# Two-layer encoder trunk: one weight slot used once, a query tile inside the attention loop, both heads' meta columns in one block, and the last expert group behind the round count

**Trace summary.** The page is one execution under the profiler, slowest core; times in us unless marked ns, Lnnn a source line. Parts: engine busy times, 40 slices in busy tenths (PEclk is TensorE's granted clock), DMA queues, the critical chain, the costliest instruction groups (busy, mean ns, idle before and its releaser), DMA issues.

```text
span 755.1 us, 11041 instructions
## 1 busy us (share of the span) xinstructions
PE 644.7 (85%) x4720; PEld 396.1 (52%) x4720; DVE 252.6 (33%) x586; ACT 173.9 (23%) x358; POOL 60.5 (8%) x43
## 2 busy tenths in 40 slices
PE   3999998997999999599769997997899786676683
PEld 3796997355566473274224344666656363243231
DVE  5355435123132333023214477923213221211213
ACT  5653350032200010010005236823111010000002
POOL 4222260000000000000001530000000000000000
PEclk9999999997999999699989998999799998898878
DMA  9760345991999999999995413069899999999991
GB/s 302 274 221 1 117 128 168 372 419 60 406 422 400 422 421 421 420 420 421 420 398 212 168 30 139 1 205 423 335 421 420 420 421 421 421 420 421 419 398 67
DMA packets 46043, 233.93 MB, mean 310 GB/s; under 512 B 4464, under 2 KB 4720, under 8 KB 23456
## 3 DMA queue, kind: packets, MB, share of 16 engines
q1 hardware_dynamic: 45152, 232.34, 76.9%
q0 software_dynamic: 832, 0.76, 0.7%
HBM read 232.02 MB, written 1.05 MB: 309 GB/s over the span
## 4 chain that ended last, share of the span: by engine, by line
PE 64%; SPq 16%; DMA 12%; DVE 4%; issue 2%; ACT 2%; DVEq 0%; ACTq 0%
SPq L376 10%; PE bank L1768 9%; SPq L379 6%; PE bank L1832 6%; PE bank L1856 5%; PE bank L1805 5%; PE bank L1465 5%; PE bank L1466 4%; PE bank L1467 4%; PE bank L1819 4%; DMA ring<-in_moe_w_down 4%; PE bank L1674 4%; DMA rows<-in_moe_w_down 4%; PE bank L1920 4%; DMA ring<-in_moe_w_up 3%
## 5 line engine op out<-in xcount | busy, mean ns | idle before, releaser
L1768 PE MATMUL bank<-ring,hnT 128*32 128x256 f32 (+1 forms) x1576 | 135.8, 447 | 38.8 <-DMA ring<-in_moe_w_gate 20.9
L1768 PEld LDWEIGHTS bank<-ring,hnT 128*32 128x32 f32 x1576 | 66.7, 124 | 91.1 <-issue 29.3
L1856 PE MATMUL bank<-moe_scratch 128*128 128x512 f32 (+1 forms) x160 | 78.5, 615 | 1.7 <-ACT moe_scratch L770 1.6
L1225 DVE TENSOR_TENSOR h<-bank,h 128x512 f32<-128x512 f32 (+1 forms) x80 | 55.1, 689 | 46.1 <-PE bank L1856 46.1
L1805 PE MATMUL bank<-ring,moe_scratch 128*32 128x512 f32 x472 | 61.2, 622 | 6.6 <-DMA ring<-in_moe_w_down 4.2
L1832 PE MATMUL bank<-sel,hn 128*128 128x256 f32 x240 | 59.1, 405 | 0.0
L1832 PEld LDWEIGHTS bank<-sel,hn 128*128 128x128 f32 x240 | 58.0, 337 | 0.0
L1247 DVE TENSOR_TENSOR moe_scratch<-moe_scratch,bank 128x256 f32<-128x256 f32 x16 | 6.7, 421 | 146.2 <-ACT moe_scratch L764 146.2
L1465 PE MATMUL bank<-hnT_hi,mix_hi 128*128 128x272 f32 x160 | 47.2, 295 | 2.6 <-DVE scratch L1070 1.7
L1856 PEld LDWEIGHTS bank<-moe_scratch 128*128 128x128 f32 (+1 forms) x160 | 22.2, 169 | 51.6 <-issue 42.3
L764 ACT ACTIVATE moe_scratch<-bank 128x256 f32<-128x256 f32 x16 | 6.2, 384 | 184.0 <-PE bank L1768 184.0
(11 more groups left out here) (300 smaller groups left out, 888.5 us busy)
## 6 DMA issues: line engine op xcount, KB each, us to landing
ring<-in_moe_w_down SPq DMA_DIRECT2D x59, 1024.0 KB, 26.0
ring<-in_moe_w_gate SPq DMA_DIRECT2D x48, 1024.0 KB, 23.0
ring<-in_moe_w_up SPq DMA_DIRECT2D x44, 1024.0 KB, 23.2
ring<-in_sc_w_in SPq DMA_DIRECT2D x12, 1024.0 KB, 12.3
tail<-in_moe_w_up SPq DMA_DIRECT2D x10, 1024.0 KB, 26.4
tail<-in_moe_w_gate SPq DMA_DIRECT2D x7, 1024.0 KB, 22.2
ring<-in_moe_w_gate SPq DMA_DIRECT2D x13, 512.0 KB, 8.3
ring<-in_moe_w_up SPq DMA_DIRECT2D x13, 512.0 KB, 8.9
```

What stands on the lines that cost most here:

```text
L1225: nc.vector.tensor_tensor(hh, B[[7, 4][k % 2]][0:n, :], hh, ALU.add).then_inc(sem(f"h_added{l}"), 1)
L1768: return mm(bank[at, :], xT[:, c, mine], right, start=(c == 0), stop=(c == KC - 1))
L1856: mm(B[[7, 4][k % 2]][0:m, :], selgT[:, TILE_AT[t]:TILE_AT[t] + m], y[:, half, :], start=True, stop=True).then_inc(sem(f"sc_ps{l}"), 1)
```

**Old kernel.**

- median of 3 runs: 759.37 us (755.58 to 759.63)
- profiled execution: 756.89 us, its span 755.1 us
- busy: PE, DVE, ACT, POOL: 644.7 (85%), 252.6 (33%), 173.9 (23%), 60.5 (8%) us
- DMA, mean over the span: 310 GB/s, 233.93 MB
- DMA, slices inside the expert stages: 420 to 422 GB/s
- chain that ended last: PE 64%, SPq 16%, DMA 12%, DVE 4%, issue 2%, ACT 2%

**Reference program.**

```python
def reference(x, meta_tokens, ...):            # x (1, 256, 1024), meta (16, 1024)
    h = concat([meta, x], axis=1)               # 272 tokens
    for i in range(2):
        hn = rms_norm(h, norm_mix[i])
        if i % 2 == 0:
            h = h + conv_gla_mixer(hn, ...)     # short conv + gated linear attention
        else:
            h = h[:, 16:] + gqa_axial_mixer(hn, ...)   # no meta queries, meta keys stay
        h = h + hierarchical_moe(rms_norm(h, norm_ffn[i]), ...)
    return rms_norm(h, norm_final)

def gqa_axial_mixer(h, ...):                    # 16 query heads, 4 key/value heads of 64
    u = h @ w_in                                # 1024 -> 1024 + 2 * 256
    q = apply_rope(rms_norm(q, q_norm), cos, sin)
    k = apply_rope(rms_norm(k, k_norm), cos, sin)
    s = einsum('bqhgd,bkhd->bhgqk', q_blk, k) * 64 ** -0.5   # 272 keys, 16 of them meta
    return einsum('bhgqk,bkhd->bqhgd', softmax(s), v) @ w_out

def hierarchical_moe(h, ...):                   # 32 experts of 1024 x 256, top 2 of one group
    for e in range(32):
        he = silu(xt @ w_gate[e]) * (xt @ w_up[e])
        out = out + gates[:, e:e+1] * (he @ w_down[e])
```

**Patch.** Five things. (1) A nineteenth (layer 0) and twentieth (layer 1) slot, `ONCE`, in the memory of `moe_scratch` that later holds the gates, activations and outputs of a group. It takes unit 0 and is not loaded again; the other units move up by one in the ring. Unit 0 is issued late: after the meta tokens' output projection in layer 0, and after the last projection of the mixer in layer 1. (2) The last query tile is projected in two halves inside the first two head pairs, into bank 7, copied out to `q_raw`, and its statistics, rotation and transposes fall into pairs 1 and 2. Its square root on ScalarE now stands between two sets of exponentials. (3) For the odd head of a pair the key columns are read with the meta keys behind the others, so the meta probabilities of both heads lie side by side: two products turn them instead of four, and one block product with a block `vm` adds both heads' meta values instead of two. (4) Vector and Scalar load the round count and branch ahead of their last group of experts. (5) A further copy of the meta keys' transposes, by ScalarE.

```diff
+    ONCE = 19
+    def slot_of(l, i):
+        return RING_ORDER[l][(i - 1) % RING[l]] if i else ONCE
...
-        slots.append(rows[:, 2 * D:4 * D])
+        slots += [rows[:, 2 * D:4 * D], moe_scratch[:, ONCE_AT:ONCE_AT + UNIT]]
...
-        kT1 = carve(KVH, T)
+        kT1 = carve(KVH, T + NM)
+        side_by_side = probs[:, :, :].rearrange("p (s o) n -> p s (o n)", o=2)
...
                 wait_mix_read(sp, 1, NMIX[1] - 1)
-                for i in range(16, 19):
+                for i in (0, 17, 18, 19):
                     unit(1, i)
...
-                for i in range(first, NU):
-                    if i == first or stage_of(i - first) != stage_of(i - first - 1):
+                for i in range(first + 1, NU):
+                    if i == first + 1 or stage_of(i - first) != stage_of(i - first - 1):
                         sp.wait_ge(sem(f"stage_done{l}"), stage_of(i - first) + 1)
...
-                one_round(0)
+                all_but_last(0)
                 act.wait_ge(sem("rounds_known"), l + 1)
                 more = act.value_load(more_rounds[0:1, l:l + 1], min_val=0, max_val=ROUNDS - 1)
                 with act.If(more > 0):
                     with act.Fori(0, more) as r:
-                        one_round(r + 1)
+                        groups(r, (NQ - 1,))
+                        all_but_last(r + 1)
+                groups(more, (NQ - 1,))
...
-                one_round(0, True)
+                all_but_last(0, True)
                 dve.wait_ge(sem("rounds_known"), l + 1)
                 more = dve.value_load(more_rounds[0:1, l:l + 1], min_val=0, max_val=ROUNDS - 1)
...
+                last_group(more)
...
+            def last_query():
+                act.wait_ge(sem("proj_ps"), PROJ["q2"] + 2)
+                nc.scalar.activation(q_raw, B[7][:, :].rearrange("p (h d) -> p h d", h=8), ACT.Copy).then_inc(sem("parts"), 1)
+                act.wait_ge(sem("parts"), 4)
+                act.wait_ge(sem("head_var"), 6)
+                nc.scalar.activation(qsq[:, :, :], q_raw, ACT.Square).then_inc(sem("q_sq"), 1)
...
             qT_out(1)
-            for p in range(8):
-                if p:
-                    oT_out(p - 1)
+            exps(1, 0)
+            exps(1, 1)
+            last_query()
+            pT_out(0)
+            for p in range(1, 8):
+                oT_out(p - 1)
                 if p < 7:
                     exps(p + 1, 0)
                 pT_out(p)
                 if p < 7:
                     exps(p + 1, 1)
+                if p == 1:
+                    head_root(7, 40, 48)
...
-                for i in range(2):
-                    for o in range(2):
-                        last = mm(B[6][32 * o:32 * o + 32, i * P:(i + 1) * P], probs[:, 4 * (p % 2) + 2 * i + o, 0:32], ident, start=True, stop=True)
+                if p == 2:
+                    pe.wait_ge(sem("qT_dve"), 3)
+                for i in range(2):
+                    last = mm(B[6][0:2 * NM, i * P:(i + 1) * P], side_by_side[:, 2 * (p % 2) + i, SEQ:SEQ + 2 * NM], ident, start=True, stop=True)
...
-                for o in range(2):
-                    last = mm(B[7][64 * o:64 * o + 64, 0:2 * P], vm[:, o, hv], pTm[:, p % 2, :], start=False, stop=True)
+                last = mm(B[7][:, 0:2 * P], vm[0:2 * NM, p // 2, :], pTm[0:2 * NM, p % 2, :], start=False, stop=True, skip_group_check=True)
...
-            q_transposes(0)
+            q_transposes(0, 0)
+            q_transposes(0, 1)
             att_scores(0, 0)
             att_scores(0, 1)
-            q_transposes(1)
-            for p in range(8):
+            query_tile(2, 2, B[7], (0,))
+            q_transposes(1, 0)
+            att_scores(1, 0)
+            att_scores(1, 1)
+            query_tile(2, 2, B[7], (1,))
+            turn_probs(0)
+            for p in range(1, 8):
                 if p < 7:
                     att_scores(p + 1, 0)
-                if p:
-                    att_values(p - 1)
+                att_values(p - 1)
                 if p < 7:
                     att_scores(p + 1, 1)
+                if p == 2:
+                    pe.wait_ge(sem("pTm_ev"), 2)
+                    q_transposes(1, 1)
                 turn_probs(p)
```

More of the change, by code:

```diff
@@ L81, in down_stage @@
         return gate_up_stages(q)[-1] + 1
+    def slot_of(l, i):
+        return RING_ORDER[l][(i - 1) % RING[l]] if i else ONCE
     def last_user(l, slot):
-        return max(i for i in range(NU) if RING_ORDER[l][i % RING[l]] == slot)
+        return max(i for i in range(NU) if slot_of(l, i) == slot)
     def landed(stage):
@@ L150, in build_program @@
         turns.close()
+        ONCE_AT = 3 * 8 * SLOTS + T + 3 * F + 2 * W - UNIT
         moe_scratch = sb("moe_scratch", [P, KC * T + UNIT])
@@ L213, in build_program @@
         vs = carve(3, KVH * HD)
-        vm = carve(2, KVH * HD)
+        vm = carve(KVH, 2 * HD)
         rope_a = carve(QH // 2, HD)
@@ L228, in build_program @@
         hstat = carve(4, 48)
+        q_raw = slots[HOME + 1][:, UNIT - W:UNIT].rearrange("p (h d) -> p h d", h=8)
         spent[0] = 0
@@ L367, in unit @@
                 kind, e, half = UNITS[i]
-                dst = slots[RING_ORDER[l][i % RING[l]]]
+                dst = slots[slot_of(l, i)]
                 if kind == "gu":
@@ L383, in first_units0 @@
                 sp.wait_ge(sem("proj_ps"), PROJ["ac"] + 4)
-                for i in (6, 7):
+                for i in (7, 8):
                     unit(0, i)
                 sp.wait_ge(sem("proj_ps"), PROJ["ab"] + 4)
-                for i in (8, 9, 0, 1):
+                for i in (9, 10, 1, 2):
                     unit(0, i)
@@ L391, in first_units0 @@
                 sp.wait_ge(sem("ya_ready"), 4)
-                for i in (2, 3, 4, 5, 14, 15, 16, 17):
+                for i in (3, 4, 5, 6, 15, 16, 17, 18):
                     unit(0, i)
-                for i in (10, 11, 12, 13):
-                    if i % 2 == 0:
-                        wait_mix_read(sp, 0, NMIX[0] - 2 + (i - 10) // 2)
+                wait_mix_read(sp, 0, NMIX[0] - 2)
+                for i in (11, 12):
+                    unit(0, i)
+                sp.wait_ge(sem("out_meta"), 2)
+                unit(0, 0)
+                wait_mix_read(sp, 0, NMIX[0] - 1)
+                for i in (13, 14):
                     unit(0, i)
@@ L401, in first_units1 @@
                 sp.wait_ge(sem("rstd_att"), 1)
-                unit(1, 0)
+                unit(1, 1)
                 wait_mix_read(sp, 1, 2)
-                for i in range(1, 4):
+                for i in range(2, 5):
                     unit(1, i)
                 sp.wait_ge(sem("oT_ps"), 8)
-                for i in range(4, 12):
+                for i in range(5, 13):
                     unit(1, i)
                 wait_mix_read(sp, 1, NMIX[1] - 2)
-                for i in range(12, 16):
+                for i in range(13, 17):
                     unit(1, i)
                 wait_mix_read(sp, 1, NMIX[1] - 1)
-                for i in range(16, 19):
+                for i in (0, 17, 18, 19):
                     unit(1, i)
@@ L438, in rest_of_units @@
                                 sp.wait_ge(sem(f"stage_done{l}"), (r + 1) * NSTAGE)
-                            elif i >= first and (i == first or stage_of(i - first) != stage_of(i - first - 1)):
+                                sp.wait_ge(sem(f"h_added{l}"), (r + 1) * NQ * 2 * len(NORM_TILES[1 + 2 * l]))
+                            elif i > first and (i == first + 1 or stage_of(i - first) != stage_of(i - first - 1)):
                                 sp.wait_ge(sem(f"stage_done{l}"), (r + 1) * NSTAGE + stage_of(i - first) + 1)
@@ L755, in x_out, with groups @@
                         last.then_inc(sem(f"x_act{l}"), 1)
-                def one_round(r):
+                def groups(r, some):
                     base = r * NQ
-                    x_first(r, 0)
-                    x_first(r, 1)
-                    for q in range(NQ):
+                    for q in some:
                         act.wait_ge(sem(f"stage_done{l}"), r * NSTAGE + gate_up_stages(q)[-1] + 1)
@@ L772, in one_round, with all_but_last @@
                             x_first(r, 2)
-                one_round(0)
+                def all_but_last(r):
+                    x_first(r, 0)
+                    x_first(r, 1)
+                    groups(r, range(NQ - 1))
+                all_but_last(0)
                 act.wait_ge(sem("rounds_known"), l + 1)
@@ L820, in k_squares @@
                     act.wait_ge(sem("pool_step"), 6)
-                    nc.scalar.activation(vm[0:n, 0, :], bank[0:n, 256:512], ACT.Copy, scale=stats[0:n, 2, 3, 0:1]).then_inc(sem("kv_raw"), 1)
+                    nc.scalar.activation(vm[0:n, :, 0:HD], bank[0:n, 256:512].rearrange("p (h d) -> p h d", h=KVH), ACT.Copy, scale=stats[0:n, 2, 3, 0:1]).then_inc(sem("kv_raw"), 1)
                 head_root(nth, KVH * t, KVH * t + KVH, n)
@@ L838, in _ @@
             q_squares(0, 0)
```

(100 more changed lines are left out.)

23 lines of the change are left out of this document (10 added, 13 removed).

**Estimate beforehand.** It took expert stages as bound by weight loads, the attention by TensorE. 2.7 + 0.5 + 1.5 + 1.0 = 5.7 us off 759.37, set slightly lower at 752.8 us because the profiled execution beat the median; range 748.5 to 756.8.

**Outcome.** New time over old: 0.9969, so close to no change.

| | before | after |
|---|---|---|
| median of 20 runs | 757.68 us (755.48 to 760.14) | 755.86 us (753.17 to 757.25) |
| ratio to before | | 0.9969, 95% interval 0.9956 to 0.9982 |
| span of the profiled execution | 755.1 us | 754.3 us |

What follows compares the result with a forecast made beforehand.

Steps and rivals of the forecast that it cites:

- four terms: Whole kernel: gains of 2.7 us at the end, 0.5 at layer 0's end, 1.5 in the attention, 1.0 from the slot.
- the attention at 1.5 us faster: Attention: 3.4 us gained at the start, 2 us given back in pairs 1 and 2, next to nothing from meta products.
- The start: Start of the attention: the moved query tile fills TensorE's waits and the slow first transposes of probabilities, 3.4 us gained.
- Pairs 1 and 2: Attention pairs 1 and 2: late square root puts two 1.28 us table loads among ScalarE's exponentials; 2 us given back.
- The meta products: Attention, turning the meta probabilities and adding meta values: the new products bring next to nothing.
- new idle time ahead of the first scores: Start of the attention: first scores still need the rotated queries and both copies, so new idle time arises; no separate size.
- The branch: Ahead of the last norm VectorE's 2.81 us idle goes, 2.7 us gained; at layer 0's end TensorE gains about 0.5 us.
- The slot: Layer 1 expert weights: three loads instead of four follow the first stage, about 1 us gained; nothing in layer 0.

**Why the prediction was wrong.**

The forecast was 5.7 us off the time; measured are 2.3 (0.31%, interval 0.18 to 0.44%). The direction was right, one of four terms had the wrong sign. That the median, 755.86 us, lies inside the forecast's 748.5 to 756.8 us is partly luck: over 20 runs the kernel before took 757.68 us, and not the 759.37 of three runs that the forecast subtracted from.

**The main cause.** The changed attention gives back what the other parts bring. With the whole attention put back, and the extra slot and the earlier branch kept, the kernel took 750.6 us, 0.96% (0.69 to 1.23%) under before, where the full change is 0.31% under. From the first scaled copy of the layer to the first weight issue behind the attention it is 92.47 us with the old attention and 95.11 with the new one. This delays every later weight load. The forecast had the attention at 1.5 us faster; the traces have it 2.64 us slower: 0.7 gained up to the transposes of the second pair, 2.6 lost in pairs 1 and 2, and 0.7 lost behind them. That miss of 4.1 us is larger than the whole error, and it has three parts:

- *The start, forecast as 3.4 us gained.* Up to the transposes of the second pair 0.7 us are gained (62.64 us from the mark against 63.32 with the old attention). The forecast took the waits of before, and the slow first transposes of probabilities (1.94 us where later ones take 1.09), for gaps that the moved tile would fill. The waits moved instead: TensorE's waits there add up to 4.40 us (1.27 and 3.13) where they were 5.31 (0.83, 2.88 and 1.60) with the old attention. And the slow transposes were no gap: the granted clock was 0.50 under them, from 460 to 464 us in the trace of before. After the change it is 0.50 from 448 to 454 us, the first scores take 2.18 us instead of 1.19, and the half query tile takes 5.19 us instead of 3.70. The forecast named new idle time ahead of the first scores but priced no clock for it. With the copies of the turned queries moved ahead of the next tile's statistics, the second wait was 0.90 us, the clock stayed at 1.00 and the attention was 4.27 us shorter, though the runs gained only 1.3 us (-0.6 to 3.1) by it. A second reason for the late queries was not taken away by any kernel: VectorE was held at one small operation for 4.53 us, to 443.83 us, and then prepared queries without a gap until 0.1 us before the first scores.
- *Pairs 1 and 2, forecast as 2 us given back.* It is 2.6 us (11.28 against 8.70 us from the transposes of pair 1 to those of pair 3, with the old attention). The size was near, the reason given was wrong: with the square root and its two table loads gone the stretch still took 11.23 us. VectorE was busy 10.49 us of it. A rotation of four operations, a scale and a copy landed on an engine that had been busy 7.97 of 8.69 us already, and the forecast had looked at ScalarE's slack only. That VectorE sets the pace there is read from its busy time and from TensorE's wait of 0.97 us for it, and was not tested by taking its work away.
- *The meta products, forecast as next to nothing.* They cost 0.19 us in each pair where TensorE does not wait for VectorE: 1.64 us instead of 1.45 from the value products to the next scores, 4.53 instead of 4.35 for a pair. With the old products put back the kernel was 2.4 us (0.5 to 4.4) faster than the full change, the attention 1.10 us shorter and the pair 4.35 us again. Before, the two meta products used the same two column halves as the value products and followed 0.91 us behind their start; the block product of 128 columns follows at 1.02 us. By the Trainium skill, "TensorEngine Tiling (Array Packing)", Key Properties, changing the tiling mode drains TensorE, while tiles of one mode run in parallel; the 0.11 us ahead of the block product agree. The other 0.08 us lie between the meta products and the scores (0.62 us instead of 0.54), where the tile form changes in both kernels.

**The branch, forecast as 2.7 + 0.5 us: right.** With it put back behind the last group the kernel was 3.4 us (1.6 to 5.2) slower than the full change, and VectorE's idle time ahead of the last norm was back at 2.77 us. At the end of layer 0 the traces give 0.44 us (the full change against this kernel) and 0.86 us (the old attention against before, which differ in the slot too). A third place was not forecast: from the first weight issue behind the attention to the end of the first expert stage it is 43.2 and 43.4 us in the two kernels with the branch behind the last group, and 42.3 to 42.4 in the six with the branch ahead of it. Why is not known.

**The slot, forecast as 1 us: right within what can be measured.** Without it the kernel was 0.5 us slower (-1.5 to +2.5), and the way from the attention to the last weights 1.3 us longer. The reason given holds: one slot more moves one load into idle time, and the next issue waits for the second stage all the same, 8.6 us after the first. In the trace of before that issue is at 548.79 us, 0.4 us earlier than the 549.16 that the forecast used.

**What stays open.** The runs put the attention at 4.9 us (2.7 to 7.2), its own stretch at 2.64. The profiled executions of these two kernels differ by 2.8 us, and that of the old attention was the slowest of its six, so the rest would lie in executions without a trace. The parts do not add up either: the slot and the branch with the old attention brought 7.3 us, while taking each away from the full change cost 0.5 and 3.4 us; the gap of 3.4 us is about as wide as the intervals. The last down product is one place where more can go: it started 4.66 us after the engine's last work, the clock was 0.50 for most of it, and it took 5.9 us in all, where before it waited 1.98 us and took 3.6. With the old attention it took 5.3 us, so this does not tell the two apart; with the old meta products it waited 1.99 us and took 3.6 at full clock.

**What to carry to other kernels.**

Work moved "into the gaps" of an engine must be set against the order of the engines that feed it: here two copies stood behind the next tile's statistics, so the gap opened before the moved work and the clock fell under it. Look at the granted clock before taking a slow instruction for a gap: it may be slow because of an earlier wait. Ask of every engine in the loop what its busy share is, not only of the one whose table loads catch the eye. And fewer matmuls were no gain here, where the ones they replaced ran side by side on halves of the array: count the time from start to start. What stands behind the last wait of a kernel (here loading a count and branching, 2.8 us) is worth moving ahead of a wait.

**What the runs showed of the hardware.**

A GpSimd subtraction of two SBUF tiles and a VectorE operation on eight columns that were issued together ended together, 4.5 us later; the same operation takes 0.23 us elsewhere:

```profile
439.29 4.51 POOL L516 TENSOR_TENSOR mix_lo<-ring,mix_lo 128x2048 fp32r<-128x2048 f32 x1 [2.63 <-ACT mix_lo L843]
439.30 4.53 DVE L1354 TENSOR_SCALAR scratch<-scratch,eps_var 128x8 f32<-128x8 f32 x1
```

Before the change the same subtraction came later, from 441.79 to 446.30 us, and held such an operation for only 1.97 us, to 446.33. After it ScalarE rounds its last weight block at 437.31 us instead of 439.82, so that the subtraction now starts together with the statistics of the second query tile. The rotation of that tile starts right behind, so this is part of why the rotated queries were late. The Trainium skill, "SBUF — State Buffer", Who interferes with whom, says that VectorE in a 2-port mode and GpSimd contend and that the later one fully blocks; the two rows agree, though no row shows which mode VectorE was in. No kernel here took the subtraction away, so its share of the delay is not measured.

The two table loads among the exponentials cost ScalarE 1.28 us each, and with them gone the stretch from the transposes of pair 1 to those of pair 3 took 11.23 us instead of 11.28: ScalarE was not the engine that the others waited for.
